# A mixer layer on eight cores: v normalised by ScalarE, w_sgu masked and summed in another order, gate tiles of w_ada loaded sooner

## The chip, the cores and the metric

The kernel runs on the 8 cores of one Trainium2 chip. Cores 0 to 3 lie on one die, 4 to 7 on the other. Every core runs the same program on 256 of the 2048 tokens, with no exchange between cores. The metric is the device time of one execution on the slowest core, in microseconds (us).

## The reference

One layer is computed: adaLN modulation of a LayerNorm, one input projection into five parts, a pooling mixer (A) and a spatial gating unit (B), each with a SiLU gate, one output projection, and a gated residual with a LayerNorm.

```python
mod = silu(c) @ w_ada + b_ada                       # 1024 -> 3 x 1024
shift, scale, gate = split(mod, 3)
h = layer_norm(x) * (1 + scale) + shift
xa, ga, u, v, gb = split(h @ w_in, 5)               # 1024 -> 5 x 512
ya = pool_mixer(xa, w_pool, pool_scale) * silu(ga)  # window means less xa, per-group product
v = layer_norm(gelu(v), per head of 128) * sgu_ln_g + sgu_ln_b
w = where(causal, w_sgu, 0)                         # 4 heads of 128 x 128
yb = gelu(u) * (w @ v + b_sgu) * silu(gb)
y = concat([ya, yb]) @ w_out
out = layer_norm(2 ** 0.25 * x + gate * y) * ln_g + ln_b
```

All inputs and the output are float32.

## The kernel before

A core holds its 256 tokens as two tiles of 128 (`TILES`). The program is written by hand: every engine has its own list of instructions, and semaphores order them between engines. Each engine runs its list in order, so an instruction that waits holds up all that stand behind it.

Weights come in float32 and are split in two: ScalarE rounds a tile to the form that TensorE takes in one pass (`high_a`, `high_b`), VectorE subtracts that from the tile and keeps the rest (`low_a`, `low_b`), and TensorE makes three products of each pair (lines 774 to 776, `product`). Phase A takes eight tiles of w_in (xa, v, u) until about 60 us. Phase B takes 16 units of 1024 columns, numbered n: units 0 to 3 are gate B's columns, 4 to 7 gate A's (`gate_unit`), 8 to 11 the rows of w_out that belong to branch B, 12 to 15 those of branch A (`out_product`). `low_b(n)` on VectorE must be done before TensorE takes unit n.

The gate of the last line of the layer is silu(c) times the last third of w_ada. It is computed on VectorE: w_ada's transposed tiles of 128 x 1024 are multiplied by c's row and summed (`gate_of`, line 567, eight in all; a tile loaded by SyncE holds two of them). The eight columns of sums get their bias (`gate_cols`, line 754), are turned into rows by TensorE (`gate_as_rows`, line 794), and are copied by ScalarE. TensorE does this ahead of unit 14.

Branch B needs v normalised per head. VectorE takes the statistics (`v_stats_of`), GpSimd raises the variance to the power -1/2 (`v_rstd`, line 359), and VectorE subtracts the mean and multiplies (`v_norm_of`, line 605). GpSimd also masks w_sgu to its causal half (line 363) and computes the window means (`pool_group`, g from 0 to 3). TensorE sums the masked w_sgu over its rows with a matrix of ones (line 887), from which VectorE makes the bias (`sgu_bias`); it multiplies the normalised v by w_sgu (`sgu_product`, line 876) behind unit 4, and the window means by w_pool (`pool_product`, line 900) behind unit 8. `y_sgu` and `y_pool` (line 650) on VectorE join these products with the gates; ScalarE and VectorE split the results (`y_high_of`, `y_low_of`).

SyncE issues all loads in one list. Phase B's units have six landing places (`B_LAND`), so unit n is loaded once `low_b(n - 6)` is done; w_ada's tiles have three (`M_SLOTS`). `GATES_AFTER` says behind which units the four tiles of gates are issued.

## Time and profile before

| | us |
|---|---|
| median of 2 runs (lowest, highest) | 127.29 (127.23, 127.35) |
| profiled execution | 127.14 |
| its span on the slowest core (core 0) | 125.4 |
| spans of the eight cores | 123.4 to 125.4 |
| TensorE busy on core 0 | 99.4 (79%) |
| VectorE busy | 104.0 (83%) |
| ScalarE busy | 58.3 (46%) |
| GpSimd busy | 31.4 (25%) |

The span is that from the first to the last instruction of a core; the execution's time has some more at its ends. Busy shares are means over the whole span. Matmuls are pipelined and their ends are modelled, so a matmul's start to the next one's start says more than its length. The page names the engines PE (TensorE, with PEld for its loads of weights), DVE (VectorE), ACT (ScalarE), POOL (GpSimd) and SP (SyncE). The granted clock is that of TensorE, as a share of full speed.

### The profile page before, as it was taken

The numbers are of one execution on the slowest core, as the hardware profiler recorded it, in microseconds if no ns is written. First come the engines' busy times: TensorE is split into PE (matmuls) and PEld (weight loads), VectorE is DVE, ScalarE is ACT, GpSimd is POOL, SyncE is SP. The second block draws the span as 40 slices with busy tenths as digits, with TensorE's granted clock in tenths as the row PEclk, the third lists the DMA queues.
The fourth block names the chain that finished last, engine by engine and source line by source line (L and its number), as shares of the span: only waits on it lengthen the run. The fifth ranks groups of instructions, "written<-read, shape, count | busy, mean of one in ns | idle before, by whom it ended". The sixth has DMA issues, their size and how long they took to land.

```text
span 125.4 us, 1742 instructions; the slowest of 8 cores (123.4 to 125.4 us)
## 1 busy us (share of the span) xinstructions
PE 99.4 (79%) x621; PEld 87.9 (70%) x621; DVE 104.0 (83%) x200; ACT 58.3 (46%) x96; POOL 31.4 (25%) x43
## 2 busy tenths in 40 slices
PE   0677859496958969977996999999999988999500
PEld 0517547396757859967995899999988855789400
DVE  0658589877798969979598999799999999689891
ACT  4347693643438082549999008072357633004010
POOL 2027000000000000000388899950000000005970
PEclk9999999999999999999998999889998889999985
DMA  1999999999999999998899999980079960000224
GB/s 35 229 328 263 321 325 335 346 329 362 341 350 330 343 346 328 337 355 279 241 323 289 329 345 345 316 333 27 0 261 297 355 260 0 5 0 0 84 84 167
DMA packets 7009, 31.17 MB, mean 249 GB/s; under 512 B 796, under 2 KB 1096, under 8 KB 5593
## 3 DMA queue, kind: packets, MB, share of 16 engines
q1 hardware_dynamic: 6944, 31.03, 74.8%
q8 instruction: 5, 0.08, 0.3%
q10 hardware_dynamic: 57, 0.02, 0.1%
q14 instruction: 3, 0.02, 0.1%
HBM read 30.01 MB, written 1.05 MB: 248 GB/s over the span
## 4 chain that ended last, share of the span: by engine, by line
DVE 39%; DMA 26%; PE 18%; ACT 7%; SPq 4%; issue 2%; POOL 2%; DVEq 1%; ACTq 0%
DMA w_float<-in_w_a 26%; DVE w_ada L567 13%; DVE w_low L543 7%; PE banks L774 5%; PE banks L776 5%; PE banks L775 5%; DVE w_low L538 5%; ACT w_high L398 3%; DVE y_low L656 2%; DVE h_low L543 2%; PE banks L876 2%; ACT w_high L408 2%; DVE v_stats L596 1%; DVE x_norm_turned L650 1%; DVE x_norm L678 1%
## 5 line engine op out<-in xcount | busy, mean ns | idle before, releaser
L774 PE MATMUL banks<-h_high,w_high 128*128 128x256 f32 (+1 forms) x128 | 37.8, 295 | 9.2 <-DVE h_low L591 7.6
L775 PE MATMUL banks<-h_low,w_high 128*128 128x256 f32 (+1 forms) x128 | 36.7, 287 | 0.0
L776 PE MATMUL banks<-h_high,w_low 128*128 128x256 f32 (+1 forms) x128 | 36.7, 286 | 0.0
L774 PEld LDWEIGHTS banks<-h_high,w_high 128*128 128x128 f32 x128 | 24.8, 193 | 11.2 <-DVE w_low L538 10.5
L567 DVE SCALAR_TENSOR_TENSOR w_ada<-w_ada,c_row 128x1024 f32<-128x1024 f32 x24 | 28.5, 1220 | 2.0 <-DMA w_ada<-in_mods 2.0
L775 PEld LDWEIGHTS banks<-h_low,w_high 128*128 128x128 f32 x128 | 24.8, 194 | 0.6 <-issue 0.2
L776 PEld LDWEIGHTS banks<-h_high,w_low 128*128 128x128 f32 x128 | 24.9, 194 | 0.0
L398 ACT ACTIVATE w_high<-w_float 128x512 fp32r<-128x512 f32 (+2 forms) x22 | 13.9, 659 | 17.3 <-DMA w_float<-in_w_a 17.3
L538 DVE TENSOR_TENSOR w_low<-w_float,w_high 128x512 fp32r<-128x512 f32 (+2 forms) x22 | 15.8, 738 | 5.1 <-ACT w_high L398 5.0
L543 DVE TENSOR_TENSOR w_low<-w_float,w_high 128x1024 fp32r<-128x1024 f32 x14 | 17.5, 1255 | 0.5 <-ACT w_high L408 0.5
L408 ACT ACTIVATE w_high<-w_float 128x1024 fp32r<-128x1024 f32 x14 | 14.2, 1055 | 0.7 <-DMA w_float<-in_w_b 0.7
L353 POOL TENSOR_SCALAR xa_over_window<-xa_over_window,sgu_pool_count_keep 128x64 f32<-128x64 f32 x1 | 0.5, 455 | 48.8 <-ACT xa_over_window L480 48.8
L774 PE MATMUL banks<-w_high,y_high 128*128 128x512 f32 (+1 forms) x30 | 11.2, 374 | 0.5 <-DVE w_low L543 0.5
L775 PE MATMUL banks<-w_low,y_high 128*128 128x512 f32 (+1 forms) x30 | 10.9, 364 | 0.0
L776 PE MATMUL banks<-w_high,y_low 128*128 128x512 f32 (+1 forms) x30 | 10.9, 363 | 0.0
L370 POOL TENSOR_TENSOR z_rstd<-z_var_eps,minus_half 128x1 f32<-128x1 f32 x2 | 1.9, 958 | 30.0 <-DVE z_var_eps L674 30.0
L774 PEld LDWEIGHTS banks<-w_high,y_high 128*128 128x128 f32 x30 | 6.0, 202 | 1.7 <-DVE w_low L543 1.0
L519 ACT ACTIVATE x_norm<-x_norm,z_rstd 128x512 f32<-128x512 f32 (+1 forms) x2 | 1.2, 616 | 12.9 <-POOL z_rstd L370 12.9
L418 ACT ACTIVATE h_high<-x_norm_turned,mod_cols 128x272 fp32r<-128x272 f32 x8 | 4.8, 603 | 4.2 <-DVE mod_cols L574 4.2
L776 PEld LDWEIGHTS banks<-w_high,y_low 128*128 128x128 f32 x30 | 6.1, 203 | 0.8
L775 PEld LDWEIGHTS banks<-w_low,y_high 128*128 128x128 f32 x30 | 6.1, 203 | 0.7
L774 PE MATMUL banks<-w_high,h_high 128*128 128x512 f32 x16 | 6.4, 397 | 0.3 <-ACT x_norm_turned L412 0.3
(105 smaller groups left out, 171.7 us busy)
## 6 DMA issues: line engine op xcount, KB each, us to landing
w_ada<-in_mods SPq DMA_DIRECT2D x11, 1024.0 KB, 13.5
w_float<-in_w_b SPq DMA_DIRECT2D x16, 512.0 KB, 8.1
w_float<-in_w_a SPq DMA_DIRECT2D x7, 768.0 KB, 16.1
x<-in_x SPq DMA_DIRECT2D x2, 512.0 KB, 6.7
w_ada<-in_mods SPq DMA_DIRECT2D x2, 512.0 KB, 9.5
w_ada<-in_rows SPq DMA_DIRECT2D x2, 512.0 KB, 10.1
out<-x_norm SPq DMA_DIRECT2D x3, 256.0 KB, 2.0
sgu_pool_count_keep<-in_smalls SPq DMA_DIRECT2D x1, 544.5 KB, 12.4
```

The lines of the kernel that those rows point to most:

```text
L370: gp.tensor_tensor(zrs[:, j:j + 1], zve[:, j:j + 1], minus_half[:, 0:1], ALU.pow).then_inc(z_rstd, 1)
L398: nc.scalar.activation(a_split(k)[0][:, cut], a_land(k)[:, cut], ACT.Copy).then_inc(w_high, 1)
L408: nc.scalar.activation(b_split(n)[0], b_land(n), ACT.Copy).then_inc(w_high, 1)
L418: high = nc.scalar.activation(hH[:, k, :], xT[:, k, :], ACT.Identity, bias=shift, scale=scale)
L538: vec.tensor_tensor(low, a_land(k)[:, part_cols(k, part)], high.bitcast(F32), ALU.subtract).then_inc(w_low, 1)
L543: vec.tensor_tensor(low, b_land(n), high.bitcast(F32), ALU.subtract).then_inc(w_low, 1)
L567: vec.scalar_tensor_tensor(out=block_of, in0=block_of, scalar=1.0, in1=c_row[:, :], op0=ALU.mult, op1=ALU.mult, accum_out=total).then_inc( ...
L656: vec.tensor_tensor(pair_of(yL, pair), pair_of(y, pair), pair_of(yH, pair).bitcast(F32), ALU.subtract)\
L774: mm(to, sh, mh, start=start, stop=False, **check)
L775: mm(to, sh, ml, start=False, stop=False, **check)
L776: return mm(to, sl, mh, start=False, stop=stop, **check)
L876: last = mm(bank[:, SGU_BANK + pair, at:at + P], gv[:, j, cut], ws[:, cut], start=True, stop=True)
```

## The change

The change does five things. (1) GpSimd masks w_sgu right behind the masking of the halo, then does the first `v_rstd`, `pool_group(0)`, the second `v_rstd`, and the other groups. (2) TensorE's sum over w_sgu stands behind unit 3 instead of unit 1. (3) v's normalisation goes to ScalarE as scale and bias, eight instructions between `high_b(4)` and `high_b(5)`; VectorE only computes the bias (`v_offset_of`, line 611 of the changed kernel). (4) The four tiles of gates are issued behind units 5, 7, 9 and 11 instead of 7, 9, 10 and 12. (5) VectorE's products on them stand in other places, and `sgu_bias` stands behind `gb_gate`.

```diff
--- before.py
+++ after.py
@@ -56,7 +56,7 @@
 LN_POOL = 2 * P
 M_SLOTS = 3
 GATE_PAIRS = KT // 2
-GATES_AFTER = (7, 9, 10, 12)
+GATES_AFTER = (5, 7, 9, 11)
 SMALLS = 2 * G * P + G * HALO + 1
 
 V_C, V_MOD, V_GATE, V_SCALE = 0, KT, 3 * KT, 4 * KT
@@ -124,6 +124,7 @@
         xst, xmv = sb("x_stats", [P, NX, 2, 6]), sb("x_mean_var", [P, NX, 2])
         xve, xrs, xoff = sb("x_var_eps", [P, NX]), sb("x_rstd", [P, NX]), sb("x_offset", [P, NX])
         vst, vmv = sb("v_stats", [P, TILES, G, 6]), sb("v_mean_var", [P, TILES, G, 2])
+        voff = sb("v_offset", [P, TILES, G])
         vve, vrs = sb("v_var_eps", [P, TILES, G]), sb("v_rstd", [P, TILES, G])
         zst, zmv = sb("z_stats", [P, TILES, 3, 6]), sb("z_mean_var", [P, TILES, 2])
         zve, zrs = sb("z_var_eps", [P, TILES]), sb("z_rstd", [P, TILES])
@@ -175,7 +176,7 @@
         xa_done, v_done = sem("xa_done"), sem("v_done")
         xa_copied, halo_masked, group_pooled = sem("xa_copied"), sem("xa_halo_masked"), sem("group_pooled")
         v_gelu, u_gelu, v_stats, v_rstd = sem("v_gelu"), sem("u_gelu"), sem("v_stats_ready"), sem("v_rstd_ready")
-        v_normed = sem("v_normalised")
+        v_offset, v_normed = sem("v_offset_ready"), sem("v_normalised")
         ws_summed, bias_ready = sem("w_sgu_rows_summed"), sem("sgu_bias_ready")
         bs_summed, bs_spread = sem("b_sgu_spread_in_psum"), sem("b_sgu_spread")
         gb_silu, ga_silu, ub_ready = sem("gb_silu"), sem("ga_silu"), sem("u_times_gate_ready")
@@ -352,16 +353,17 @@
             pool.wait_ge(small_landed, 16)
             gp.tensor_scalar(XS[:, :, 0:HALO], XS[:, :, 0:HALO], keep[:, 0:1], None, ALU.mult).then_inc(halo_masked, 1)
             pool.wait_ge(halo_masked, 1)
-            pool_group(0)
-
-            for j in range(TILES):
-                pool.wait_ge(v_stats, j + 1)
-                gp.tensor_tensor(vrs[:, j, :], vve[:, j, :], minus_half[:, :], ALU.pow).then_inc(v_rstd, 1)
-
-            pool.wait_ge(small_landed, 16)
             heads = ws[:, :].rearrange("p (h t) -> p h t", h=G)
             gp.affine_select(out=heads, in_=heads, compare_op=ALU.is_ge, fill=0.0, base=0,
                              pattern=[[0, G], [1, P]], channel_multiplier=-1).then_inc(ws_masked, 1)
+
+            def v_rstd_of(j):
+                pool.wait_ge(v_stats, j + 1)
+                gp.tensor_tensor(vrs[:, j, :], vve[:, j, :], minus_half[:, :], ALU.pow).then_inc(v_rstd, 1)
+
+            v_rstd_of(0)
+            pool_group(0)
+            v_rstd_of(1)
             for g in range(1, G):
                 pool_group(g)
 
@@ -489,6 +491,12 @@
             nc.scalar.activation(silu_first[:, :], minus_half[:, 0:1], ACT.Silu)
             high_b(3)
             high_b(4)
+            for j in range(TILES):
+                act.wait_ge(v_offset, j + 1)
+                for h in range(G):
+                    head = gv[:, j, h * P:(h + 1) * P]
+                    last = nc.scalar.activation(head, head, ACT.Identity, bias=voff[:, j, h:h + 1], scale=vrs[:, j, h:h + 1])
+                last.then_inc(v_normed, 1)
             high_b(5)
             act.wait_ge(b_done, GB_UNITS)
             for pair in range(PAIRS):
@@ -597,15 +605,11 @@
                 aggregate([vmv[:, j, h, :] for h in range(G)], [vst[:, j, h, :] for h in range(G)], last)
                 vec.tensor_scalar(vve[:, j, :], vmv[:, j, :, 1], EPS, None, ALU.add).then_inc(v_stats, 1)
 
-            def v_norm_of(j):
+            def v_offset_of(j):
 
                 dve.wait_ge(v_rstd, j + 1)
-                for h in range(G):
-                    head = gv[:, j, h * P:(h + 1) * P]
-                    last = vec.scalar_tensor_tensor(out=head, in0=head, scalar=vmv[:, j, h, 0:1],
-                                                    in1=vrs[:, j, h:h + 1].broadcast_to([P, P]),
-                                                    op0=ALU.subtract, op1=ALU.mult)
-                last.then_inc(v_normed, 1)
+                vec.scalar_tensor_tensor(out=voff[:, j, :], in0=vmv[:, j, :, 0], scalar=-1.0, in1=vrs[:, j, :],
+                                         op0=ALU.mult, op1=ALU.mult).then_inc(v_offset, 1)
 
             def gb_gate(pair):
 
@@ -719,32 +723,32 @@
             v_stats_of(0)
             low_b(2)
             v_stats_of(1)
+            v_offset_of(0)
             low_b(3)
-            for j in range(TILES):
-                v_norm_of(j)
+            v_offset_of(1)
             low_b(4)
-            sgu_bias()
+            gate_of(0, 0)
             low_b(5)
+            gate_of(0, 1)
             for pair in range(PAIRS):
                 gb_gate(pair)
+            sgu_bias()
             low_b(6)
             y_sgu()
             low_b(7)
             y_low_of(2)
             y_low_of(3)
             low_b(8)
-            gate_of(0, 0)
-            gate_of(0, 1)
-            low_b(9)
             gate_of(1, 0)
             gate_of(1, 1)
+            low_b(9)
+            gate_of(2, 0)
             low_b(10)
             for pair in range(PAIRS):
                 y_pool(pair)
             low_b(11)
             y_low_of(0)
             y_low_of(1)
-            gate_of(2, 0)
             gate_of(2, 1)
             low_b(12)
             gate_of(3, 0)
@@ -880,7 +884,7 @@
             pe.wait_ge(xa_copied, TILES)
             for n in range(GB_UNITS):
                 gate_unit(n)
-                if n == 1:
+                if n == GB_UNITS - 1:
                     pe.wait_ge(ws_masked, 1)
                     pe.wait_ge(ones_ready, 1)
                     pe.wait_ge(u_gelu, 1)
```

On VectorE the first place is that between the statistics of v's second tile and the joining of branch B. Names: `w_low` is low_b, `v_gelu` is v, `w_ada` a gate product, `u_gelu` gate B's product, `sgu_bias` the bias. Before:

```order
L549 BN_AGGR v_mean_var<-v_stats 128x2 x4
L598 TENSOR_SCALAR v_var_eps<-v_mean_var 128x4
L543 TENSOR_TENSOR w_low<-w_float,w_high 128x1024
L605 SCALAR_TENSOR_TENSOR v_gelu<-v_gelu,v_mean_var,v_rstd 128x128 x8
L543 TENSOR_TENSOR w_low<-w_float,w_high 128x1024
L621 SCALAR_TENSOR_TENSOR sgu_bias<-banks,vector_cols,sgu_bias 128x128 x4
L543 TENSOR_TENSOR w_low<-w_float,w_high 128x1024
L614 TENSOR_TENSOR u_gelu<-gate_b,u_gelu 128x512 x2
L543 TENSOR_TENSOR w_low<-w_float,w_high 128x1024
L635 SCALAR_TENSOR_TENSOR gate_b<-banks,vector_cols,sgu_bias 128x256 x4
```

Now:

```order
L606 TENSOR_SCALAR v_var_eps<-v_mean_var 128x4
L611 SCALAR_TENSOR_TENSOR v_offset<-v_mean_var,v_rstd 128x4
L551 TENSOR_TENSOR w_low<-w_float,w_high 128x1024
L611 SCALAR_TENSOR_TENSOR v_offset<-v_mean_var,v_rstd 128x4
L551 TENSOR_TENSOR w_low<-w_float,w_high 128x1024
L575 SCALAR_TENSOR_TENSOR w_ada,gate_sums<-w_ada,c_row 128x1024
L551 TENSOR_TENSOR w_low<-w_float,w_high 128x1024
L575 SCALAR_TENSOR_TENSOR w_ada,gate_sums<-w_ada,c_row 128x1024
L618 TENSOR_TENSOR u_gelu<-gate_b,u_gelu 128x512 x2
L625 SCALAR_TENSOR_TENSOR sgu_bias<-banks,vector_cols,sgu_bias 128x128 x4
L551 TENSOR_TENSOR w_low<-w_float,w_high 128x1024
L639 SCALAR_TENSOR_TENSOR gate_b<-banks,vector_cols,sgu_bias 128x256 x4
```

The eight subtractions and products on `v_gelu` have gone, two small `v_offset` stand in their place, two of the eight gate products (`w_ada`) stand ahead of `u_gelu`, and `sgu_bias` behind it.

The second place on VectorE is that from the joining of branch A (`x_norm_turned<-gate_a`) to the last split of a unit (`h_low`). Before:

```order
L650 SCALAR_TENSOR_TENSOR x_norm_turned<-gate_a,vector_cols,banks 128x256 x4
L543 TENSOR_TENSOR w_low<-w_float,w_high 128x1024
L656 TENSOR_TENSOR y_low<-x_norm_turned,y_high 128x512 x2
L567 SCALAR_TENSOR_TENSOR w_ada,gate_sums<-w_ada,c_row 128x1024 x2
L543 TENSOR_TENSOR w_low<-w_float,w_high 128x1024
L567 SCALAR_TENSOR_TENSOR w_ada,gate_sums<-w_ada,c_row 128x1024
L543 TENSOR_TENSOR w_low<-w_float,w_high 128x1024
L567 SCALAR_TENSOR_TENSOR w_ada,gate_sums<-w_ada,c_row 128x1024
L754 TENSOR_TENSOR gate_cols<-gate_sums,vector_cols 128x8
L543 TENSOR_TENSOR h_low<-w_float,h_high 128x1024 x2
```

Now:

```order
L575 SCALAR_TENSOR_TENSOR w_ada,gate_sums<-w_ada,c_row 128x1024
L551 TENSOR_TENSOR w_low<-w_float,w_high 128x1024
L654 SCALAR_TENSOR_TENSOR x_norm_turned<-gate_a,vector_cols,banks 128x256 x4
L551 TENSOR_TENSOR w_low<-w_float,w_high 128x1024
L660 TENSOR_TENSOR y_low<-x_norm_turned,y_high 128x512 x2
L575 SCALAR_TENSOR_TENSOR w_ada,gate_sums<-w_ada,c_row 128x1024
L551 TENSOR_TENSOR w_low<-w_float,w_high 128x1024
L575 SCALAR_TENSOR_TENSOR w_ada,gate_sums<-w_ada,c_row 128x1024
L551 TENSOR_TENSOR w_low<-w_float,w_high 128x1024
L575 SCALAR_TENSOR_TENSOR w_ada,gate_sums<-w_ada,c_row 128x1024
L758 TENSOR_TENSOR gate_cols<-gate_sums,vector_cols 128x8
L551 TENSOR_TENSOR h_low<-w_float,h_high 128x1024 x2
```

Behind the joining of branch A four gate products stood, and now three; the fourth has moved ahead of it.

On GpSimd the place is that behind the masking of the halo (`xa_over_window<-xa_over_window,...`). The masking of w_sgu is AFFINE_SELECT on `sgu_pool_count_keep`. Before:

```order
L353 TENSOR_SCALAR xa_over_window<-xa_over_window,sgu_pool_count_keep 128x4x16
L342 TENSOR_TENSOR sum_a<-xa_over_window 128x256
L346 TENSOR_TENSOR sum_a<-sum_a,sgu_pool_count_keep 128x16
L347 TENSOR_TENSOR pooled_less_x<-sum_a,xa 128x256
L359 TENSOR_TENSOR v_rstd<-v_var_eps,minus_half 128x4 x2
L363 AFFINE_SELECT sgu_pool_count_keep<-sgu_pool_count_keep 128x512
L342 TENSOR_TENSOR sum_a<-xa_over_window 128x258
```

Now:

```order
L354 TENSOR_SCALAR xa_over_window<-xa_over_window,sgu_pool_count_keep 128x4x16
L357 AFFINE_SELECT sgu_pool_count_keep<-sgu_pool_count_keep 128x512
L362 TENSOR_TENSOR v_rstd<-v_var_eps,minus_half 128x4
L343 TENSOR_TENSOR sum_a<-xa_over_window 128x256
L347 TENSOR_TENSOR sum_a<-sum_a,sgu_pool_count_keep 128x16
L348 TENSOR_TENSOR pooled_less_x<-sum_a,xa 128x256
L362 TENSOR_TENSOR v_rstd<-v_var_eps,minus_half 128x4
L343 TENSOR_TENSOR sum_a<-xa_over_window 128x258
```

The masking now stands ahead of all others, and pool_group(0) (three rows, `sum_a` and `pooled_less_x`) between the two `v_rstd`.

## Rows read from the trace of the kernel before

**Rows 1.** Cores: span from first to last instruction, mean granted TensorE clock.

```profile
core 0: 125.4 us, clock 0.951
...
core 7: 124.9 us, clock 0.943
```

**Rows 2.** Stretches of core 0: length, busy PE PEld DVE ACT POOL (instructions), clock, DMA share, GB/s.

```profile
65.00:69.00 4.00, 2.83 (x21) 2.62 (x20) 3.46 (x14) 3.76 (x5) 3.42 (x4) 0.82 1.01 290
69.00:77.75 8.75, 8.75 (x71) 8.27 (x71) 8.75 (x16) 2.20 (x4) 8.04 (x10) 1.00 0.98 335
77.75:86.25 8.50, 8.50 (x67) 8.50 (x66) 7.75 (x12) 3.93 (x5) 5.30 (x6) 0.82 0.80 278
86.25:93.75 7.50, 7.50 (x52) 6.97 (x51) 7.50 (x12) 2.98 (x4) 0.00 (x0) 1.00 0.28 96
93.75:103.50 9.75, 9.27 (x42) 7.63 (x42) 9.75 (x16) 5.39 (x6) 0.00 (x0) 0.82 0.86 303
```

**Rows 3.** Timeline of TensorE, core 0: start, length, instruction, [idle before it <-releaser].

```profile
67.23 0.30 PE L776 MATMUL banks<-h_high,w_low 128*128 128x256 f32 x1
...
68.70 1.17 PE L887 MATMUL banks<-sgu_pool_count_keep,ones 128*128 128x512 f32 x2 [1.17 <-POOL sgu_pool_count_keep L363]
...
92.28 1.92 PE L900 MATMUL banks<-pooled_less_x,sgu_pool_count_keep 128*128 128x256 f32 x8
...
102.47 0.43 PE L776 MATMUL banks<-w_high,y_low 128*128 128x512 f32 x1
...
103.38 0.50 PE L774 MATMUL banks<-w_high,y_high 128*128 128x512 f32 x1 [0.48 <-DVE w_low L543]
...
104.73 1.09 PE L794 MATMUL banks<-identity,gate_cols 128*128 128x128 f32 x8 [0.40 <-DVE gate_cols L754]
...
107.00 0.50 PE L774 MATMUL banks<-h_high,y_high 128*128 128x512 f32 x1 [0.17 <-DVE h_low L543]
```

**Rows 4.** Core 7: TensorE's longest wait (total, times, longest), and one stretch.

```profile
PE banks L887 <- POOL sgu_pool_count_keep L363: 1.8, 1, 1.8
...
64.25:79.75 15.50, 13.73 (x97) 12.91 (x97) 13.80 (x26) 6.53 (x9) 14.48 (x17) 0.82 1.00 319
```

**Rows 5.** Timeline of VectorE, core 0.

```profile
68.06 5.24 DVE L605 SCALAR_TENSOR_TENSOR v_gelu<-v_gelu,v_mean_var,v_rstd 128x128 f32<-128x128 f32 x8
...
82.77 1.76 DVE L543 TENSOR_TENSOR w_low<-w_float,w_high 128x1024 fp32r<-128x1024 f32 x1
...
93.63 1.65 DVE L650 SCALAR_TENSOR_TENSOR x_norm_turned<-gate_a,vector_cols,banks 128x256 f32<-128x256 f32 x4
...
100.97 1.22 DVE L567 SCALAR_TENSOR_TENSOR w_ada<-w_ada,c_row 128x1024 f32<-128x1024 f32 x1
...
102.11 1.22 DVE L543 TENSOR_TENSOR w_low<-w_float,w_high 128x1024 fp32r<-128x1024 f32 x1
...
104.59 2.35 DVE L543 TENSOR_TENSOR h_low<-w_float,h_high 128x1024 fp32r<-128x1024 f32 x2
```

**Rows 6.** Timeline of GpSimd, core 0.

```profile
62.16 0.61 POOL L342 TENSOR_TENSOR sum_a<-xa_over_window 128x256 f32<-128x256 f32 x1
...
64.06 1.88 POOL L359 TENSOR_TENSOR v_rstd<-v_var_eps,minus_half 128x4 f32<-128x4 f32 x1 [0.17 <-DVE v_var_eps L598]
...
67.50 1.14 POOL L363 TENSOR_SCALAR_AFFINE_SELECT sgu_pool_count_keep<-sgu_pool_count_keep 128x512 f32<-128x512 f32 x1
...
82.38 1.06 POOL L347 TENSOR_TENSOR pooled_less_x<-sum_b,xa 128x256 f32<-128x256 f32 x1
```

**Rows 7.** Timeline of ScalarE, core 0.

```profile
75.55 1.09 ACT L495 ACTIVATE gate_b<-banks 128x512 f32<-128x512 f32 x2 [6.78 <-PE banks L776]
...
120.79 0.51 ACT L519 ACTIVATE x_norm<-x_norm,z_rstd 128x256 f32<-128x256 f32 x1 [4.87 <-POOL z_rstd L370]
```

**Rows 8.** SyncE's issue of the first gate tile, and its time to landing.

```profile
61.15 0.44 SPq L267 DMA_DIRECT2D w_ada<-in_mods  x1
...
w_ada<-in_mods SPq DMA_DIRECT2D x1, 1024.0 KB, 10.5
```


## The prediction

> **What bounds the kernel now.** First the view of the cores: core 0 is the slowest at 125.4 us, core 7 follows at 124.9 [rows 1]. The profiled execution took 127.14 us, 1.74 more than core 0's span; the median of the two runs is 127.29. The sum is made on core 0 against 127.14.
>
> Then the table by stretches of core 0 [rows 2]. The reader is to see that from 57 us on TensorE and VectorE are both nearly full (8.50 and 7.75 of 8.50 us, 7.50 and 7.50 of 7.50), and that TensorE's granted clock changes between 1.00 of its upper level (2.4 GHz) and 0.82 on the mean of a stretch, which is between its two levels. Where two engines are full, taking work from one pays only where the other waits for it.
>
> So the third view is TensorE's own timeline from 67 to 107 us [rows 3]. It waits at four places. (1) The sum of w_sgu (L887) starts at 68.70; the matmul ahead of it started at 67.23 and holds the engine about 0.13 (8.75 / 71 = 0.12 at 1.00 [rows 2], somewhat more at 0.82), so 1.34 us are lost, all for the masking of w_sgu on GpSimd. (2) At 103.38 it waits for low_b(13): ready from 102.73, twice 0.13 behind the last start of a matmul with twice the columns, 0.65 lost. (3) At 104.73 it waits for gate_cols, 0.40 by its row. (4) At 107.00, for low_b(15), 0.17 by its row. Each stop also costs about 0.1 until the matmuls follow closely again (the first one lasts 0.50 where others last 0.43 or less). Together 1.34 + 0.75 + 0.5 + 0.4 = 3.0 us: no more than this can be won in this stretch at an unchanged clock. Core 7 has the same first wait, 1.8 us [rows 4].
>
> The fourth view is VectorE's timeline [rows 5], which shows who makes TensorE wait at (2) to (4). TensorE's pool product ends at 92.28 + 1.92 = 94.20 [rows 3]; y_pool (L650) ends at 95.28, and from there VectorE works without a pause to 104.59 + 2.35 = 106.94, the end of low_b(15). That tail is 11.66 us long and hangs on TensorE's pool product at its start.
>
> **The change part by part.**
>
> *Masking of w_sgu and its sum on TensorE.* The masking starts at 67.50 because GpSimd first does pool_group(0) (62.16 to 64.06) and both v_rstd [rows 6]. It now stands ahead of them and takes 62.1 to 63.2; the first v_rstd still starts near 64.06, since its input comes only then. The sum, 1.17 us of TensorE [rows 3], moves from behind unit 1 to behind unit 3, where its mask is ten us old. The 1.34 us go; the 1.17 stay. What VectorE makes of the sum, sgu_bias, is moved behind the products of gate B, so nobody waits for it early.
>
> *The new order on GpSimd.* The second v_rstd now has pool_group(0) ahead of it: 64.06 + 1.88 + 1.9 = 67.8, ending near 68.8 instead of 67.5, where the masking now begins [rows 6]. VectorE asks for it behind low_b(3), whose end is the start of the old v normalisation, 68.06 [rows 5]: a new wait of 0.7 us. Behind it in the queue stand low_b(4) and all that follows; next below is what covers it. The groups 1 to 3 start where they did (68.6), and end at 83.44 [rows 6] as before, some 8 us ahead of the pool product.
>
> *v normalised by ScalarE.* VectorE loses eight instructions, 68.06 + 5.24 = 73.30 [rows 5], and gets two of 128x4, an estimated 0.2 each; with the wait of 0.7 it is 4.0 us ahead. ScalarE gets eight of 128x128 with scale and bias from columns. A 128x256 one with a scale column takes 0.51 [rows 7]; half the columns cost less, the bias column more, so I take 0.4: 3.2 us, between 1.6 (a start every 0.2) and 4.1. ScalarE is idle for 6.78 us until 75.55 [rows 7], which hides it; without that cover it would delay low_b(5). The products on v start near 77, the normalised v is there by 71.
>
> *Gate products spread.* Each is 1.14 from start to start (100.97 to 102.11); two low_b in a row take 2.35 [rows 5]. Two now stand ahead of gate B's products, so of the 4.0 us 2.3 are spent again: low_b(6) to low_b(9) come at most 1.7 us sooner than before, less where VectorE itself has to pause for the products on v, against a TensorE that is 1.34 sooner. What slack they have is read at low_b(7), which ends at 82.77 + 1.76 = 84.5 at the latest [rows 5]. TensorE does 71 matmuls in 8.75 us [rows 2], so 2.9 for the 24 of a unit; with units 7 and 8 ahead of the pool product at 92.28 it reaches unit 7 near 86.5. Two us of slack cover the difference, and it costs nothing. VectorE's pauses are then the wait for v_rstd, that for the products on v and that for the pool product.
>
> *The tail.* One gate product, gate_of(2,0), leaves the stretch behind y_pool. The tail becomes 11.66 - 1.14 = 10.52 us. The pool product comes 1.34 sooner, so y_pool ends at 93.94 and low_b(15) at 104.46 instead of 106.94: 2.48 sooner. TensorE without its four waits would be there at 107.00 - 3.0 = 104.0, so VectorE still ends last, by 0.5. Of the 3.0 us, 2.5 are won; what follows low_b(15), from the first piece of the output to the stores, is unchanged and moves as a whole.
>
> *Transfers.* SyncE's queue puts the first gate tile ahead of b6 and b7. At 335 GB/s [rows 2] its 1.05 MB delay these two by 3.1 us. They land then near 70 and 71.5, and ScalarE splits them behind 76.6 now [rows 7], and with unit 3 of gate B done near 73, from 74 on in the changed kernel: nothing is lost. The tile, issued at 61.15 and landed 10.5 later [rows 8], is issued some 1.5 sooner and has 3.1 us less ahead of it, so it is there near 68.5; VectorE wants it at 70. The other tiles need only slots that are long free, but the fourth: it waits for gate_of(0,1), which stood behind low_b(8) and now ends near 73.5. b13 to b15 and the two broadcast rows stand behind it and come sooner. DMA's pause near 86 to 90 (0.28 of the stretch [rows 2]) fills.
>
> *The clock, the unknown.* On core 0 the first stretch at 0.82 lasts 4.0 us and ends at 69.0, 0.3 behind the end of the wait for the mask; the next two last 8.5 and 9.75 [rows 2]. If that wait ended it, its removal gives it some 5 us more at 0.82, 5 x 0.18 = 0.9 us. Against it: on core 7, of the other die, a stretch at 0.82 runs from 64.25 to 79.75 through a longer such wait [rows 4]. The price is between 0 and 0.9; the row nearest (the same core) speaks for the upper end, the other die for none. I take 0.4. A gain is left out: no row shows a higher clock for a fuller engine.
> The Trainium skill (TensorE: Matmul & The Clock Gate, "Seeing it yourself") says that under dense matmul work a peak-current limiter takes a whole die to 13/16 of the clock and holds it while the load lasts; by that the sum would be the 130.0 of the slower rival below, and not 125.0. In this trace the 13/16 is there (0.82) and the holding is not: from 86.25 to 93.75 TensorE is busy 7.50 of 7.50 us at 1.00 [rows 2].
>
> **Sum.** -1.34 (mask) - 1.14 (one gate product off the tail) + 0.4 (clock) = -2.1 from 127.14: 125.0 us. Core 7, 124.9 less its own 1.8 [rows 4], stays below core 0, whose span would be 123.3.
>
> **The rivals.** Two per cent (to 124.7) is about what a measurement of this kernel can tell from no change.
> - Forecast: gain of 1.6 to 2.9, 124.2 to 125.5 us. Chance 0.60.
> - TensorE takes all its waits back because y_pool comes sooner than I have it: 3.0 to 3.3, 123.8 to 124.2. For it: only 0.5 us separate VectorE from TensorE at the end. Against: the tail has no pause in it. 0.08.
> - The clock takes back the mask's gain, 0.9 of 1.34, and pushes a later stretch at 0.82 into the tail: 125.5 to 126.4. 0.18.
> - The change does not do what it says: the gate tile or v_rstd is late, VectorE's pauses are elsewhere and the tail is not shortened, only part of the mask's wait goes: 126.4 to 127.3. 0.09.
> - Slower: a fuller TensorE keeps its die at 0.82 from 65 to the last product at 117. Core 0 has 4.0 + 8.5 + 9.75 = 22.3 us there now; it would be 52, that is 30 more x 0.18 = 5.4 lost against 2.5 won, 130.0 us. It decides from 14 us of added time at 0.82 (2.5 / 0.18). The row of 86.25 speaks against it. 0.05.
>
> Faster by over 2% needs less than 124.7: some 0.4 of the first case and the second, 0.32. Slower by over 2%: 0.05. The rest, 0.63, is within. The range 124.0 to 126.4 holds the first and third case and half of the second, and leaves out some 0.18.
>
> **What would show it.** In the profile of the changed kernel the wait of L887 for GpSimd is gone, and the sum starts right behind a matmul near 73. A wait of VectorE for v_rstd of some 0.7 stands behind low_b(3). ScalarE's eight activations lie between 68 and 72. No low_b of units 4 to 9 is waited for. From the end of y_pool to the end of low_b(15) 10.5 us pass, and from there to the end of the span as many as now. DMA has no pause at 86. It is wrong if TensorE waits for low_b(5) to low_b(9) or for normalised v, if core 0's time at 0.82 grows by over 5 us, or if the stretch ahead of 57 us moves.

## The result, and the profile after

The changed kernel takes 125.69 us (median of 11 runs, 125.01 to 127.84) where the kernel before takes 127.18 (10 runs, 126.64 to 129.59): a ratio of 0.9894, interval 0.9866 to 0.9921, 1.3 us less. The forecast was 125.0, 2.1 less than 127.14. In the profiled execution (125.86 us) core 6 is the slowest; its columns are span and mean granted clock:

```profile
core 0: 122.4 us, clock 0.936
...
core 6: 124.1 us, clock 0.937
```

Core 6 of after can be laid directly beside core 0 of before, since TensorE starts the last tile of phase A at 57.06 on the one and 57.08 on the other (every core's later times shift with this start, which differs by up to 2.5 us between cores and which the change does not touch). This is VectorE there (start, length, instruction, [idle before it <-releaser]); lines have moved by four to eight, L575 is the gate product, L551 low_b, L618 and L646 are u_gelu and the products on v, L660 y_low, L654 y_pool:

```profile
66.89 1.46 DVE L551 TENSOR_TENSOR w_low<-w_float,w_high 128x1024 fp32r<-128x1024 f32 x1 [0.64 <-ACT w_high L410]
69.27 0.57 DVE L611 SCALAR_TENSOR_TENSOR v_offset<-v_mean_var,v_rstd 128x4 f32<-128x4 f32 x1 [0.92 <-POOL v_rstd L362]
69.77 1.21 DVE L551 TENSOR_TENSOR w_low<-w_float,w_high 128x1024 fp32r<-128x1024 f32 x1
70.90 1.63 DVE L575 SCALAR_TENSOR_TENSOR w_ada<-w_ada,c_row 128x1024 f32<-128x1024 f32 x1
...
72.51 1.23 DVE L551 TENSOR_TENSOR w_low<-w_float,w_high 128x1024 fp32r<-128x1024 f32 x1
73.66 1.75 DVE L575 SCALAR_TENSOR_TENSOR w_ada<-w_ada,c_row 128x1024 f32<-128x1024 f32 x1
...
75.34 2.12 DVE L618 TENSOR_TENSOR u_gelu<-gate_b,u_gelu 128x512 f32<-128x512 f32 x2
77.38 1.12 DVE L625 SCALAR_TENSOR_TENSOR sgu_bias<-banks,vector_cols,sgu_bias 128x128 f32<-128x128 f32 x4
78.42 1.70 DVE L551 TENSOR_TENSOR w_low<-w_float,w_high 128x1024 fp32r<-128x1024 f32 x1
...
81.61 2.12 DVE L646 TENSOR_TENSOR x_norm_turned<-gate_b,u_gelu 128x512 f32<-128x512 f32 x2
...
84.81 1.83 DVE L660 TENSOR_TENSOR y_low<-x_norm_turned,y_high 128x512 fp32r<-128x512 f32 x2
...
87.69 1.21 DVE L575 SCALAR_TENSOR_TENSOR w_ada<-w_ada,c_row 128x1024 f32<-128x1024 f32 x1
...
93.40 1.83 DVE L654 SCALAR_TENSOR_TENSOR x_norm_turned<-gate_a,vector_cols,banks 128x256 f32<-128x256 f32 x4
...
103.39 2.35 DVE L551 TENSOR_TENSOR h_low<-w_float,h_high 128x1024 fp32r<-128x1024 f32 x2
```

From 69.27 to 105.74 VectorE has no pause at all. y_pool ends at 93.40 + 1.83 = 95.23, against 95.28 in [rows 5]; 93.94 was forecast. The end of low_b(15) comes at 105.74 instead of 106.94. So ahead of y_pool nothing was won, and the tail behind it, 105.74 - 95.23 = 10.51 us, is shorter by one gate product as forecast (10.52).

TensorE's pool product, whose result y_pool reads, on the same core:

```profile
91.97 2.27 PE L904 MATMUL banks<-pooled_less_x,sgu_pool_count_keep 128*128 128x256 f32 x8
```

It starts 0.31 sooner than in [rows 3] (92.28), where 1.34 was forecast, takes 2.27 instead of 1.92, and so ends at 94.24 against 94.20. TensorE, too, came no sooner.

Back to VectorE's list, and its lengths: a gate product takes 1.63 and 1.75 at 70.90 and 73.66, and 1.21 at 87.69. Between these times lies GpSimd's last instruction, at 83.88 (same core; L343 adds, L347 multiplies 16 columns, L348 subtracts):

```profile
69.21 0.61 POOL L343 TENSOR_TENSOR sum_a<-xa_over_window 128x258 f32<-128x258 f32 x1
69.90 1.55 POOL L343 TENSOR_TENSOR sum_b<-sum_a 128x256 f32<-128x256 f32 x1
71.53 1.09 POOL L347 TENSOR_TENSOR sum_b<-sum_b,sgu_pool_count_keep 128x16 f32<-128x16 f32 x1
72.69 1.63 POOL L348 TENSOR_TENSOR pooled_less_x<-sum_b,xa 128x256 f32<-128x256 f32 x1
74.40 1.48 POOL L343 TENSOR_TENSOR sum_a<-xa_over_window 128x262 f32<-128x262 f32 x1
...
78.01 0.22 POOL L347 TENSOR_TENSOR sum_a<-sum_a,sgu_pool_count_keep 128x16 f32<-128x16 f32 x1
78.31 0.72 POOL L348 TENSOR_TENSOR pooled_less_x<-sum_a,xa 128x256 f32<-128x256 f32 x1
...
83.88 1.59 POOL L348 TENSOR_TENSOR pooled_less_x<-sum_b,xa 128x256 f32<-128x256 f32 x1
```

Read the two lists as one. GpSimd's add at 69.90 ends at 71.45, that is 0.55 behind low_b(4) (69.77 to 70.90), and the gate product that follows low_b(4) ends 1.08 behind that add. GpSimd's 16 columns, 0.22 alone, are issued at 71.53 and end at 72.62, just behind the gate product. The same goes on to 76: each waits for the other's instruction. Beside sgu_bias at 77.38, which reads PSUM, GpSimd takes its short times (0.22, 0.72), and sgu_bias its 1.12.

The Trainium skill (SBUF — State Buffer, "Who interferes with whom") says that a VectorE instruction with two SBUF inputs contends with a GpSimd instruction that reads SBUF, that the lock on the port pair they share is exclusive, and that issue order decides who blocks. These rows agree, the undisturbed sgu_bias included; a row that does not fit the part on the order stands in the last section.

TensorE's granted clock on core 0 of after (columns as in [rows 2]):

```profile
64.00:79.25 15.25, 15.25 (x111) 14.64 (x110) 13.65 (x24) 9.26 (x17) 14.23 (x15) 0.82 0.99 324
79.25:85.50 6.25, 6.25 (x56) 6.25 (x54) 6.25 (x9) 3.16 (x4) 4.26 (x5) 1.00 1.00 330
85.50:98.25 12.75, 12.75 (x65) 11.26 (x64) 12.75 (x20) 7.72 (x10) 0.00 (x0) 0.82 0.66 231
```

28.0 us at 0.82, where [rows 2] has 22.25. Why the low stretches are longer than before is not shown. On core 6 TensorE's wait for the mask is gone, and so are those for low_b(13) and gate_cols; the one for low_b(15), 0.17, is still there.

### The profile page after: what moved, and what is told of

The parts are those of the page before. It is cut to its first block, busy times and chain, and to the rows that moved or that the text cites. A ratio compares the mean times of both kernels' runs of the same rounds, so it can differ in the third digit from the quotient of the medians.

```text
span 124.1 us, 1744 instructions; the slowest of 8 cores (122.1 to 124.1 us)
## 1 busy us (share of the span) xinstructions
PE 101.6 (82%) x621; PEld 90.8 (73%) x621; DVE 102.5 (83%) x194; ACT 61.3 (49%) x104; POOL 33.4 (27%) x43
## 4 chain that ended last, share of the span: by engine, by line
PE 33%; DVE 31%; DMA 26%; SPq 3%; ACT 2%; issue 2%; DVEq 1%; ACTq 0%
DMA w_float<-in_w_a 26%; PE banks L778 11%; PE banks L779 10%; PE banks L780 10%; DVE w_ada L575 7%; DVE w_low L551 7%; DVE w_low L546 3%; DVE y_low L660 2%; ACT w_high L400 2%; DVE h_low L551 2%; DVE x_norm_turned L646 2%; DVE x_norm_turned L654 1%; DVE gate_b L639 1%; DVE x_norm L682 1%; SPq L289 1%
## 5 line engine op out<-in xcount | busy, mean ns | idle before, releaser
L778 PE MATMUL banks<-h_high,w_high 128*128 128x256 f32 (+1 forms) x128 | 38.8, 303 | 8.4 <-DVE h_low L599 6.6
L779 PE MATMUL banks<-h_low,w_high 128*128 128x256 f32 (+1 forms) x128 | 37.5, 293 | 0.0
L780 PE MATMUL banks<-h_high,w_low 128*128 128x256 f32 (+1 forms) x128 | 37.5, 293 | 0.0
L778 PEld LDWEIGHTS banks<-h_high,w_high 128*128 128x128 f32 x128 | 25.7, 201 | 10.5 <-DVE w_low L546 9.8
L575 DVE SCALAR_TENSOR_TENSOR w_ada<-w_ada,c_row 128x1024 f32<-128x1024 f32 x24 | 29.6, 1259 | 1.5 <-DMA w_ada<-in_mods 1.5
L779 PEld LDWEIGHTS banks<-h_low,w_high 128*128 128x128 f32 x128 | 25.7, 201 | 0.6 <-issue 0.3
L780 PEld LDWEIGHTS banks<-h_high,w_low 128*128 128x128 f32 x128 | 25.8, 202 | 0.0
L551 DVE TENSOR_TENSOR w_low<-w_float,w_high 128x1024 fp32r<-128x1024 f32 x14 | 17.7, 1272 | 0.6 <-ACT w_high L410 0.6
L434 ACT ACTIVATE y_high<-x_norm_turned 128x512 fp32r<-128x512 f32 x4 | 2.5, 632 | 8.9 <-DVE x_norm_turned L646 6.2
```

Of the source, the lines that this page charges most:

```text
L434: nc.scalar.activation(pair_of(yH, pair), pair_of(y, pair), ACT.Copy).then_inc(y_high, 1)
L551: vec.tensor_tensor(low, b_land(n), high.bitcast(F32), ALU.subtract).then_inc(w_low, 1)
L575: vec.scalar_tensor_tensor(out=block_of, in0=block_of, scalar=1.0, in1=c_row[:, :], op0=ALU.mult, op1=ALU.mult, accum_out=total).then_inc( ...
L778: mm(to, sh, mh, start=start, stop=False, **check)
L779: mm(to, sh, ml, start=False, stop=False, **check)
L780: return mm(to, sl, mh, start=False, stop=stop, **check)
```

## The experiments

In all tables "y_pool" and "end" are the end of y_pool and of VectorE's last instruction, counted from TensorE's start on the last tile of phase A of the same core; medians over the cores named. In the first set of four runs (mask_only to offset_late) die 1 ran at a lower clock than die 0 throughout (0.86 against 0.93), so cores 0 to 3 are compared there. These four ran on another occasion than before and after, so their rows compare better with each other than with those two. The times of the four are those of die 1, where y_pool ends at 40.1 to 40.4 in all of them.

| kernel | cores | y_pool | end |
|---|---|---|---|
| before | 0 to 3 | 38.26 | 65.56 |
| before | 4 to 7 | 38.69 | 66.38 |
| after | all | 38.19 | 64.36 |
| mask_only | 0 to 3 | 38.33 | 66.06 |
| tail_back | 0 to 3 | 38.30 | 65.61 |
| stall_1us | 0 to 3 | 39.44 | 65.60 |
| offset_late | 0 to 3 | 38.28 | 64.44 |
| after_again | all | 38.01 | 64.17 |
| light_pool | all | 35.45 | 61.61 |
| zero_after | all | 38.04 | 64.56 |
| zero_light | all | 35.45 | 61.61 |
| zero_before | all | 38.15 | 65.57 |
| no_wait | all | 38.53 | 63.89 |
| zero_no_wait | all | 37.86 | 62.87 |
| quiet_before | all | 37.82 | 65.37 |

**mask_only**: of the change only the masking ahead of the window sums, the sum behind unit 3 and sgu_bias behind gate B.

```diff
             pool.wait_ge(halo_masked, 1)
+            heads = ws[:, :].rearrange("p (h t) -> p h t", h=G)
+            gp.affine_select(out=heads, in_=heads, compare_op=ALU.is_ge, fill=0.0, base=0,
+                             pattern=[[0, G], [1, P]], channel_multiplier=-1).then_inc(ws_masked, 1)
             pool_group(0)
... (the same three lines go from behind v_rstd; VectorE:)
             low_b(4)
-            sgu_bias()
             low_b(5)
             for pair in range(PAIRS):
                 gb_gate(pair)
+            sgu_bias()
... (TensorE:)
-                if n == 1:
+                if n == GB_UNITS - 1:
```

> The kernel before with one part of the change: w_sgu masked first on GpSimd, its sum on TensorE behind unit 3, sgu_bias behind gate B's products. TensorE's wait of 1.3 to 1.8 us for the mask goes. If TensorE sets the pace, as the prediction's sum has it, the time falls by 1.3 (125.9 from 127.2). If VectorE paces (before, it has no pause from 67 us to y_pool but some 1 us in all), y_pool comes at most 0.5 to 0.8 us sooner: 126.4 to 126.9. If the clock takes it back, TensorE's stretch at 0.82 from 65 us on grows on cores 0 to 3 to 8 us or more and the gain is 0 to 0.5: 126.7 to 127.2.

129.15 us (128.36 to 130.07) beside 129.90 of before: no difference that can be told. The wait is gone, and y_pool comes no sooner than in the trace of before. But TensorE runs lower here. On core 0 its first low stretch lasts 15 us instead of 4.0, its pool product starts only 0.26 sooner (34.94 against 35.20, counted as in the table), and y_pool waits for the second half of it (clock columns as in [rows 2], then VectorE):

```profile
62.75:77.75 15.00, 15.00 (x109) 14.39 (x109) 14.16 (x29) 7.39 (x10) 13.90 (x17) 0.81 1.01 321
...
92.83 0.87 DVE L649 SCALAR_TENSOR_TENSOR x_norm_turned<-gate_a,vector_cols,banks 128x256 f32<-128x256 f32 x2 [0.17 <-PE banks L899]
```

So this is also what the third case of the expectation (the clock takes it back) would look like. Beside the kernel before on the same occasion, of which no trace is kept, cores 0 to 3 span 124.6 us on average instead of 125.7 (16 and 28 spans that scatter by about 1 us) at the same mean clock of 0.93. The run does not show that the mask's wait is worth nothing where the clock is the same. (The median end is 0.5 later than in before; on cores 2 and 3 a low stretch runs to 107 us here.)

**tail_back**: the changed kernel with gate_of(2, 0) back behind y_pool.

```diff
             low_b(9)
-            gate_of(2, 0)
             low_b(10)
...
             y_low_of(1)
+            gate_of(2, 0)
             gate_of(2, 1)
```

> The changed kernel with one gate product, gate_of(2,0), put back behind y_pool, where it stood before. If the tail from y_pool to low_b(15) is where the gain came from, it is 11.65 us again and the time grows by 1.1 over the changed kernel (126.8 beside 125.7). If VectorE's pace up to y_pool matters as much, y_pool comes up to 1.1 sooner in return and the time stays within 0.4.

129.59 us (128.83 to 130.13). y_pool as in the changed kernel, although VectorE has one product less ahead of it: it waits for TensorE's pool product (core 1: 0.21 ahead of it and 0.17 in its middle; core 2: 1.01). The end is 1.25 later than in the changed kernel, and 1.17 later than in offset_late: the product is paid in full in the tail.

**stall_1us**: a pause of about a microsecond given back to TensorE ahead of unit 2.

```diff
             for n in range(GB_UNITS):
+                if n == 2:
+                    wait_split_b(pe, 3)
                 gate_unit(n)
```

> The changed kernel with a wait put back on TensorE: ahead of unit 2 it waits for low_b(3), which comes some 1.0 us after unit 1 is done. If TensorE sets the pace, the time grows by 1.0 over the changed kernel (126.7 beside 125.7). If VectorE paces up to y_pool, it stays within 0.3 of it. If the clock's first low stretch is ended by such a pause, cores 0 to 3 show a short stretch (4 to 5 us) at 0.82 from 64 us, and the time stays as it is although TensorE lost 1 us.

128.19 us (127.18 to 129.31), 0.978 of before (0.967 to 0.989). The low stretch did not end with the pause (0.94 at 67.67 on core 2): on die 0 it ran to 79.6 at the earliest. So the reason for which the prediction feared 0.9 us has no support, though the pause here is somewhat shorter than the one that was removed (1.17). y_pool came 1.25 later: at this clock TensorE's microseconds count.

**offset_late**: v_offset_of(1) behind low_b(4), where v_rstd is ready.

```diff
-            v_offset_of(1)
             low_b(4)
+            v_offset_of(1)
             gate_of(0, 0)
```

> The changed kernel with v's second offset behind low_b(4) instead of low_b(3): VectorE no longer waits 0.9 us for GpSimd's second v_rstd. If VectorE alone paces y_pool, all of it comes 0.9 to 1.3 sooner: 124.6. If TensorE's pool product (at the lower clock) holds y_pool as well, it gains 0.3 at most: 125.4 to 125.7.

128.47 us (127.66 to 128.96); y_pool and end as in the changed kernel. The wait for v_rstd is gone and another stands two instructions later, since ScalarE normalises tile 1 ahead of high_b(5) and starts later. VectorE is at y_pool before TensorE's pool product all the same, and waits for it (VectorE, core 1):

```profile
71.25 1.23 DVE L551 TENSOR_TENSOR w_low<-w_float,w_high 128x1024 fp32r<-128x1024 f32 x1 [1.52 <-ACT w_high L410]
...
92.03 0.87 DVE L654 SCALAR_TENSOR_TENSOR x_norm_turned<-gate_a,vector_cols,banks 128x256 f32<-128x256 f32 x2 [0.42 <-PE banks L904]
```

In the other three of this set y_pool waits for the pool product as well, on 23 of 24 cores.

**light_pool**: the changed kernel without the window sums of groups 1 to 3.

```diff
             for g in range(1, G):
-                pool_group(g)
+                gp.tensor_tensor(pooled[:, g, :], XS[:, g, HALO:], X[:, g, :], ALU.subtract).then_inc(group_pooled, 1)
+                pool.wait_ge(group_pooled, g + 1)
```

> The changed kernel without the window sums of GpSimd's groups 1 to 3 (left out of the computation; one subtraction each stays): GpSimd is done near 70 us instead of 84. If work on GpSimd slows VectorE's instructions beside it, the gate products at 70 to 76 us take 1.22 again instead of 1.6 to 1.75, u_gelu's two 1.3 instead of 2.1, and VectorE reaches y_pool some 2 us sooner and then waits for TensorE. The time then tells who else holds y_pool: 123.9 to 124.5 if VectorE alone, 125.3 to 125.7 if TensorE's pool product at the lower clock ends at the same time.

123.59 us (123.46 to 127.8), 0.970 of before (0.966 to 0.974): 0.0192 below the changed kernel's 0.9894, which is 2.4 us of 127. But TensorE is at 1.00 from 64 to 100 us on all cores here, where the changed kernel had its stretches at 0.82; the pair at one clock follows below. VectorE on core 0:

```profile
71.43 1.76 DVE L576 SCALAR_TENSOR_TENSOR w_ada<-w_ada,c_row 128x1024 f32<-128x1024 f32 x1
...
74.78 1.21 DVE L576 SCALAR_TENSOR_TENSOR w_ada<-w_ada,c_row 128x1024 f32<-128x1024 f32 x1
...
75.93 1.28 DVE L619 TENSOR_TENSOR u_gelu<-gate_b,u_gelu 128x512 f32<-128x512 f32 x2
```

GpSimd is done at 73.8 here. The product beside it takes 1.76, the one after it 1.21, u_gelu 1.28 instead of 2.12. y_pool comes 2.7 us sooner.

**zero_after, zero_light, zero_before**: the changed kernel, light_pool and the kernel before with phase B's weights as zeros, to compare them at one clock.

```diff
... (ScalarE)
-                nc.scalar.activation(b_split(n)[0], b_land(n), ACT.Copy).then_inc(w_high, 1)
+                nc.scalar.activation(b_split(n)[0], b_land(n), ACT.Copy, scale=0.0).then_inc(w_high, 1)
... (VectorE)
-                vec.tensor_tensor(low, b_land(n), high.bitcast(F32), ALU.subtract).then_inc(w_low, 1)
+                vec.tensor_tensor(low, high.bitcast(F32), high.bitcast(F32), ALU.subtract).then_inc(w_low, 1)
```

> The changed kernel with all split weights of phase B set to zero (ScalarE scales by 0, VectorE takes the rounded tile from itself): the same instructions, but TensorE multiplies by zeros from unit 0 on, and the output is not the reference's. If the limit on the clock answers to what TensorE switches, the clock stays at 1.00 from 64 us on and TensorE wins up to 5 us of its 27 at 0.82. If the clock alone took the mask's gain, the time falls by 1 to 1.3 (124.4 to 124.7); if VectorE stands at the same pace, by 0.3 at most (125.4) although TensorE is far ahead.

> Both: weights of phase B zero, and GpSimd's window sums of groups 1 to 3 left out. With the clock at 1.00 and VectorE not slowed, the sum of the prediction should hold: 124.0 or less (y_pool 1.3 to 2 sooner, tail 10.5). If each of the two before it alone gives little and both together give 1.3 or more, then the clock and VectorE's slowed instructions held y_pool together.

> The kernel before with the weights of phase B zero, to price the change at an unchanged clock. If the clock took the mask's gain, the difference between this and the changed kernel with zeros is 2.3 to 2.5 us; if VectorE's pace did, it is 1.1 to 1.5 as without zeros.

125.53 us (ratio 0.988, 0.981 to 0.994), 123.31 (0.967, 0.959 to 0.975) and 127.59 (1.001, 0.998 to 1.004). TensorE is at 1.00 from 64 to 100 us in all three; that the zeros did this is not shown, since light_pool and after_again have it without them. At 1.00 y_pool of the changed kernel still ends at 38.04: the clock alone brings it 0.15. Without the sums as well it ends at 35.45, and the time is 2.2 us less (zero_light beside zero_after): that is the price of the sums at 1.00. A kernel without them at 0.82 was not run. From zero_before to zero_after the time falls by 1.7 us (by the ratios), between the two forecasts (2.3 to 2.5 if the clock took the mask's gain, 1.1 to 1.5 if VectorE's pace did); the cores speak for the second, with y_pool 0.11 sooner.

**after_again** (the changed kernel itself), **no_wait** and **zero_no_wait** (VectorE's waits taken out, without and with zero weights), on one chip.

```diff
-            v_offset_of(1)
             low_b(4)
+            v_offset_of(1)
...
             gate_of(2, 0)
+            gate_of(2, 1)
             low_b(10)
...
-            gate_of(2, 1)
             low_b(12)
... (ScalarE)
+                if j == 0:
+                    high_b(5)
-            high_b(5)
```

> The changed kernel itself, beside the run that follows, on one chip. As before: 1.0 to 1.2% below the kernel of before; VectorE without a pause from the 69th microsecond to low_b(15) but for the 0.9 us at v_offset, y_pool ending some 38.0 to 38.4 us and low_b(15) some 48.6 us after the last tile of phase A.

> The changed kernel with VectorE's waits taken out: v_offset of tile 1 stands behind low_b(4), ScalarE's high_b(5) between the v norm of the two tiles (so that low_b(5) does not wait for it, as it did by 1.5 us when only v_offset was moved), and the second gate product of pair 2 ahead of low_b(10), where VectorE waits for the pool product. Theory (VectorE's own chain from the 69th us to low_b(15) sets the end, its instructions lengthened by GpSimd, and TensorE reaches the pool product at the same time): the 0.9 and 0.4 us of waits go, low_b(15) and the end come 0.9 to 1.3 us sooner than in the changed kernel, and where TensorE is the later one at y_pool, y_pool ends as before and the product moved ahead of it fills the pause, which leaves 0.8 to 1.2 us. Rival A (TensorE alone sets y_pool and all behind it is fixed): only the product off the tail counts, 1.2 us, and y_pool ends no sooner. Rival B (a fixed amount of work beside GpSimd is slowed whatever the order, or transfers set the end): below 0.3 us.

> The same edit with the weights of phase B multiplied by zero (w_ada's gate columns, the gates and w_out enter TensorE as zeros; so the output is not the reference's), which left TensorE at the higher clock from 64 to 100 us in the earlier run with such weights. Theory: with TensorE unthrottled VectorE alone paces, so y_pool ends 0.1 to 1.3 us sooner although a product (1.2 us) was moved ahead of it, its pause there is near zero, and the end comes 1.2 to 1.4 us before that of the changed kernel. Rival A: as no_wait, 1.2 us by the tail. Rival B: below 0.3 us.

after_again: 126.09 us (125.53 to 128.05), 0.985 of before (0.979 to 0.992). This chip granted the higher clock nearly throughout; core 0 over the stretches shown of after:

```profile
64.00:79.25 15.25, 15.25 (x128) 14.77 (x126) 13.65 (x23) 9.22 (x16) 14.23 (x15) 1.00 0.96 319
...
85.50:98.25 12.75, 12.55 (x67) 10.55 (x67) 12.75 (x20) 8.04 (x10) 0.00 (x0) 1.00 0.65 227
```

TensorE does 128 matmuls in 15.25 us instead of 111, and y_pool ends at 38.01 against 38.19. Here it waits for VectorE (core 0: total, times, longest), and its pool product starts 2.62 us ahead of y_pool, where on core 6 of after it was 1.43:

```profile
PE banks L778 <- DVE w_low L551: 2.3, 3, 1.3
...
89.08 1.89 PE L904 MATMUL banks<-pooled_less_x,sgu_pool_count_keep 128*128 128x256 f32 x8
...
91.70 1.65 DVE L654 SCALAR_TENSOR_TENSOR x_norm_turned<-gate_a,vector_cols,banks 128x256 f32<-128x256 f32 x4
```

no_wait: 126.11 us (124.63 to 128.53), 0.980 of before (0.971 to 0.988); this interval and that of after_again overlap, so the time alone does not part them. The cores do: the end comes at 62.88 on core 7, which stays at the higher clock, 1.29 sooner than in after_again, and in zero_no_wait (124.88 us, 124.75 to 128.11) at 62.86 to 62.87 on five of eight cores. On three cores of no_wait with a stretch of some 3.5 us at 0.50 behind 101 (0, 5 and 6) it comes at 63.8 to 64.1, and on the other four at 63.8 to 64.7, each of which met something else on its way (a low stretch at 56, a late tile) that was not followed further. So the forecast of 0.9 to 1.3 holds on core 7 and on the five with zeros. Elsewhere in no_wait the end came between 0.4 sooner and 0.5 later, less than the 0.8 that was expected, and on cores 1 and 2 that was so with TensorE at 1.00 up to 115 us. On core 7 TensorE's pool product starts at 88.57 and y_pool at 92.34, so there it is VectorE that sets y_pool.

**quiet_before**: the kernel before, with zeros written in place of the window sums of groups 1 to 3, so that GpSimd reads no SBUF behind the masking.

```diff
             for g in range(1, G):
-                pool_group(g)
+                gp.memset(pooled[:, g, :], 0.0).then_inc(group_pooled, 1)
+                pool.wait_ge(group_pooled, g + 1)
```

> The kernel before, with GpSimd's window sums of groups 1 to 3 replaced by writing zeros (so the pooled part of the output is not the reference's): behind the masking GpSimd reads nothing from SBUF any more. Question: were the microseconds that VectorE loses beside GpSimd in the changed kernel created by the change, or were they in the old one as well, inside the eight pieces that normalise v (5.2 us there, 0.37 for the shortest piece and 0.77 for the middle one)? Theory (the loss was there and only moved to other instructions): the eight pieces now take 2.6 to 3.2 us together, and the y products, u_gelu, low_b(7) their shortest times, so the real work that the change took off VectorE was some 2.5 us and not 5.2. Since TensorE still waits 1.2 us or more for the mask and then paces, the time falls by less than in the changed kernel without the sums (2.4 us there): 0 to 1.2 us. Rival (v's pieces are slow by themselves, at some 0.65 from start to start): they still take about 5.2 us, and the loss in the changed kernel is new.

129.65 us (126.88 to 132.91) beside 129.72; too scattered for a ratio, and y_pool comes at 37.0 to 39.4 on the eight cores. VectorE, core 0:

```profile
68.61 2.57 DVE L606 SCALAR_TENSOR_TENSOR v_gelu<-v_gelu,v_mean_var,v_rstd 128x128 f32<-128x128 f32 x8
...
76.65 1.29 DVE L615 TENSOR_TENSOR u_gelu<-gate_b,u_gelu 128x512 f32<-128x512 f32 x2 [2.17 <-ACT gate_b L496]
```

The eight pieces take 2.57 instead of 5.24 [rows 5]. VectorE then stands still for 2.17 us for ScalarE's gate B, which waits for TensorE, and TensorE still waits 1.5 for the mask. The theory holds: 2.7 of the 5.2 us were time lost beside GpSimd.

## Why the prediction was right or wrong

The time fell within the range, and the direction and the tail were right; the largest term of the sum was not. The median lies just outside the forecast's own case (124.2 to 125.5) and within that of the third rival, for which the range had room.

**The step that failed: "VectorE loses eight instructions ... with the wait of 0.7 it is 4.0 us ahead", and "it costs nothing".** The 5.24 us of the eight pieces were read as VectorE's own work. Half of them were time lost beside GpSimd (quiet_before), and GpSimd's instructions did not go away: they now block the gate products, u_gelu, low_b(6), the products on v and y_low. From the end of low_b(3) to the start of y_pool the sum of VectorE's starts is: before 68.06 to 93.63, 25.57; minus 5.16 for v's pieces, minus 0.69 for the pause ahead of y_sgu, plus 1.42 for the wait and v_offset, plus 1.14 for gate_of(2, 0), plus 2.75 by which the instructions named are longer (0.47 + 0.53 the gate products, 0.84, 0.48, 0.63 and 0.54 the others, less 0.23 and 0.51 where the first part of y_sgu (L639) and low_b(7) are shorter). That is 25.03; the trace has 68.35 to 93.40, 25.05. Instead of 2.9 us (4.0 less the gate product ahead), VectorE needed 0.5 less up to y_pool, and lost most of that to a longer low_b(3) (1.46 instead of 1.23) and a longer y_pool (1.83 instead of 1.65). The 0.18 of the latter are as long as the wait of 0.17 for the pool product in the middle of y_pool in mask_only.

**The term "-1.34 (mask)" measured -0.05**, on the two cores laid side by side. The wait did go, and the sum stands behind unit 3 as described. But two engines meet at y_pool, and neither came sooner. TensorE spent the time in longer stretches at 0.82: "the pool product comes 1.34 sooner" became 0.31, and its end 94.24 against 94.20; in the first set of runs y_pool waits for it. VectorE would have held y_pool all the same: at 1.00, with the pool product 2.62 us ahead, it ends at 38.01 (after_again), and in the kernel before at 38.15 (zero_before). What the mask is worth therefore hangs on how low TensorE ran before. On cores 4 to 7, which had 15.5 us at 0.82 already in the kernel before [rows 4], y_pool came 0.5 sooner (38.69 to 38.22), and in the first set cores 0 to 3 of mask_only span about 1 us less than those of before beside it.

**The term "-1.14 (one gate product off the tail)" measured -1.15**, and tail_back takes 1.2 away again.

**The term "+0.4 (clock)".** Core 0 has 5.75 us more at 0.82, over the 5 that were named as a sign against the prediction; times 0.18 that is 1.0 us of TensorE's, at the upper end of the range. It is not to be added again, since the -0.05 has it already. Its reason has no support (stall_1us); why the low stretch is longer now stays open. Terms -0.05, -1.15 and 0 make -1.2, close to what core 6 against core 0 shows (the spans: 124.1 against 125.4).

**Of the smaller claims** these came out: ScalarE's pieces, 0.4 each and between 68 and 72, as these rows show (core 6, 0.41 each):

```profile
67.71 1.63 ACT L498 ACTIVATE v_gelu<-v_gelu,v_offset,v_rstd 128x128 f32<-128x128 f32 x4
69.88 1.65 ACT L498 ACTIVATE v_gelu<-v_gelu,v_offset,v_rstd 128x128 f32<-128x128 f32 x4 [0.53 <-DVE v_offset L611]
```

The first gate tile was there at 70.90 without a wait, DMA's share from 86.25 to 93.75 is 0.62 on core 6 where [rows 2] has 0.28, so the pause filled in part, and what follows low_b(15) moved as a whole. The wait for v_rstd was 0.92 instead of 0.7, and v_offset took 0.57 instead of 0.2. "No low_b of units 4 to 9 is waited for" held where TensorE ran at 0.82 and not at 1.00 (2.3 us, above). That core 0 stays the slowest did not hold: the core that starts the last tile of phase A last is the slowest in both traces. In the sum of TensorE's four waits the last is entered with 0.4, where its row and the 0.1 make 0.27; VectorE's lead at the end would be 0.3 instead of 0.5, and nothing else hangs on it.

**The rivals.** The third (125.5 to 126.4, the clock takes back 0.9 of the mask's gain) has the measured time and is right about TensorE, which lost 1.0 of its 1.34. It is half of the cause: at the higher clock y_pool came no sooner than 38.0 either, because of VectorE. The slower rival is refuted by the stretch at 1.00 from 79.25 to 85.50 with TensorE fully busy, and by the time itself.

## What to carry to other kernels

Before an instruction's length is entered as what its removal will save, compare it with the shortest one of its kind in the same trace (0.37 here, beside a middle one of 0.77): here the rest was waiting for a neighbour, and that stayed when the instructions went. Where two engines are level, a wait taken from one pays little until the other is relieved as well, and what is moved off the tail pays in full. The next step here is GpSimd's window sums: at a clock of 1.00 the kernel is 2.2 us faster without their additions in groups 1 to 3. At 0.82, where TensorE's pool product holds y_pool too, what they are worth was not measured.

## What the runs showed of the hardware

That the two engines shut each other out for whole instructions was not expected: a product of 128x1024 takes 1.63 to 1.76 us instead of 1.21, and GpSimd's instructions of 256 columns 0.94 to 1.63 instead of 0.61 to 0.73. Who comes first is no fixed turn. In the kernel before one GpSimd add, started just behind low_b(5), was held over all of low_b(5), the two of u_gelu and low_b(6), while these took their short times:

```profile
75.41 4.03 POOL L342 TENSOR_TENSOR sum_a<-xa_over_window 128x270 f32<-128x270 f32 x1
```

So issue order alone does not tell who blocks: u_gelu started 1.12 us behind this add (76.53) and was done ahead of it. What decides it was not tried.

And between means of 0.94 and 0.98 the clock was of little use as a predictor of the time: the kernel before takes 127.2 and 127.4 us on two occasions with clocks about 0.94 and 0.97, and in the changed one VectorE's last instruction ends at 64.36 by the table with 0.94 and at 64.17 with 0.98. Lower down it counts: on die 1 of offset_late, at 0.87, y_pool ends at 40.15 and VectorE at 66.5 to 67.5.
